# A two-layer mixer and mixture-of-experts step on one core: moved modulation quarters, later waits, reordered copies

**Profile.** One profiled execution on the slowest core, in us unless ns is written; L12 is line 12 of the kernel. 1 busy time (PEld: TensorE's weight loads), 2 busy tenths in 40 slices (PEclk: granted clock), 3 DMA queues, 4 the chain that ended last, 5 costly groups with the idle time before them and its releaser, 6 DMA issues.

```text
span 761.9 us, 9565 instructions
## 1 busy us (share of the span) xinstructions
PE 692.9 (91%) x3667; PEld 391.0 (51%) x3667; DVE 246.5 (32%) x525; ACT 142.2 (19%) x291; POOL 165.7 (22%) x221
## 2 busy tenths in 40 slices
PE   1789999999999999999889999799799989999990
PEld 0335544464555666556445454355445556666650
DVE  0201212211236232223641324455311732323346
ACT  2101000000221122122121110455211121222201
POOL 5001011011331222313110210167214112223212
PEclk9799999999997999999989999999999899999996
DMA  9999999299539999995590494903600999879842
GB/s 331 393 360 303 393 385 394 88 405 424 227 137 399 362 422 421 420 421 236 199 406 18 184 387 138 413 2 133 212 17 28 392 391 407 350 265 419 369 153 117
DMA packets 53207, 219.46 MB, mean 288 GB/s; under 512 B 13773, under 2 KB 20941, under 8 KB 33968
## 3 DMA queue, kind: packets, MB, share of 16 engines
q1 hardware_dynamic: 31520, 178.59, 58.9%
q0 software_dynamic: 9664, 23.41, 8.3%
q10 hardware_dynamic: 11984, 16.92, 6.3%
HBM read 206.53 MB, written 20.68 MB: 298 GB/s over the span
## 4 chain that ended last, share of the span: by engine, by line
PE 75%; DMA 14%; DVE 5%; issue 2%; ACT 1%; SPq 1%; POOL 0%; ACTq 0%; DVEq 0%; POOLq 0%
PE ps L1381 14%; PE ps L1295 11%; PE ps L1455 8%; PE ps L1406 7%; DMA pool<-in_mod_w 6%; PE ps L1491 5%; PE ps L1232 5%; DMA pool<-in_moe_w 4%; PE ps L1472 3%; PE ps L1626 3%; PE ps L1551 2%; PE ps L1337 2%; PE ps L1285 2%; PE ps L1609 1%; PE ps L1368 1%
## 5 line engine op out<-in xcount | busy, mean ns | idle before, releaser
L1381 PE MATMUL ps<-pool 128*64 128x256 f32 x928 | 103.6, 379 | 1.1 <-issue 1.1
L1381 PEld LDWEIGHTS ps<-pool 128*64 128x64 f32 x928 | 76.5, 137 | 30.4 <-issue 8.3
L1295 PE MATMUL ps<-pool,turned 128*128 128x512 f32 x192 | 84.6, 595 | 0.0
L1232 PE MATMUL ps<-pool,cs 128*32 128x512 f32 x384 | 48.8, 636 | 20.0 <-DMA pool<-in_mod_w 11.1
L1455 PE MATMUL ps<-turned,pool 128*128 128x384 f32 x192 | 64.8, 492 | 0.0
L1295 PEld LDWEIGHTS ps<-pool,turned 128*128 128x128 f32 x192 | 35.7, 190 | 41.3 <-issue 41.1
L1406 PE MATMUL ps<-pool 128*64 128x512 f32 x240 | 54.8, 597 | 1.8 <-DMA pool<-in_moe_w 0.7
L1455 PEld LDWEIGHTS ps<-turned,pool 128*128 128x128 f32 x192 | 36.8, 196 | 30.4 <-issue 8.9
L960 DVE SCALAR_TENSOR_TENSOR pool<-ps,pool 128x256 f32<-128x256 f32 x20 | 9.7, 484 | 112.1 <-PE ps L1381 112.1
L413 POOL TENSOR_SCALAR rstd<-ss 128x1 f32<-128x1 f32 x24 | 9.5, 395 | 157.4 <-ACT xn L579 125.3
L543 POOL TENSOR_SCALAR pool<-pool 128x384 f32<-128x384 f32 (+1 forms) x30 | 30.5, 1031 | 60.4 <-DVE pool L1155 60.3
(11 more groups left out here) (245 smaller groups left out, 912.9 us busy)
## 6 DMA issues: line engine op xcount, KB each, us to landing
pool<-in_moe_w SPq DMA_DIRECT2D x72, 1024.0 KB, 12.3
pool<-in_mod_w SPq DMA_DIRECT2D x24, 2048.0 KB, 11.0
turned<-in_moe_w SPq DMA_DIRECT2D x18, 1024.0 KB, 13.6
pool<-in_ev_w_in SPq DMA_DIRECT2D x6, 1024.0 KB, 20.3
y_rows<-pool ACTq DMA_DIRECT2D x8, 768.0 KB, 20.4
xn<-in_moe_w SPq DMA_DIRECT2D x6, 1024.0 KB, 14.9
pool<-y_rows ACTq DMA_DIRECT2D x12, 512.0 KB, 6.3
pool<-in_ev_w_in SPq DMA_DIRECT2D x2, 2048.0 KB, 22.0
```

The costliest lines, as they stand in the source:

```text
L1232: ins = mm(ps[32 * j:32 * j + 32, 7, :], cs32[:, 2 * part + c, :], w[:, c, j * 512:(j + 1) * 512], start=part + c == 0, stop=part + c == 4)
L1295: ins = mm(ps[:, 2 * t + n, :], yT[:, k, t * P:(t + 1) * P], weight(parts[k // 4], 4, D)[:, k % 4, n * 512:n * 512 + 512], start=k == 0, s ...
L1381: ins = mm(ps[m, k, 0:DE], hTe.rearrange("p (c n) -> p c n", c=DC)[:, cc, m], w[e][:, cc, :], start=cc == 0, stop=cc == DC - 1)
```

**Starting point.**

| | before |
|---|---|
| time, median of 3 runs | 768.74 us (764.72 to 770.04) |
| profiled execution: its own time, its span | 763.69 us, 761.9 us |
| TensorE (PE) busy | 692.9 us, 91% of the span |
| VectorE (DVE) busy | 246.5 us, 32% |
| ScalarE (ACT) busy | 142.2 us, 19% |
| GpSimd (POOL) busy | 165.7 us, 22% |
| moved by DMA | 219.46 MB, mean 288 GB/s |
| chain that ended last | PE 75%, DMA 14%, DVE 5% |

**Computes.**

```python
def adaln_params(cond, w, b):                      # 1024 -> 6 x 1024, for c_ctx and for c
    m = (jax.nn.silu(cond) @ w + b)[:, None, :]
    return jnp.split(m, 6, axis=-1)

for l in range(DEPTH):                             # DEPTH = 2
    sh1p, sc1p, ga1p, sh2p, sc2p, ga2p = adaln_params(c_ctx[None, :], mod_w[l], mod_b[l])
    sh1s, sc1s, ga1s, sh2s, sc2s, ga2s = adaln_params(c, mod_w[l], mod_b[l])
    hp = rms_norm(xp, norm1_g[l]) * (1.0 + sc1p) + sh1p
    hs = rms_norm(xs, norm1_g[l]) * (1.0 + sc1s) + sh1s
    if l % 2 == 0:
        op, os_ = even_mixer(hp, ...), even_mixer(hs, ...)
    else:
        # odd_project: z = h @ w_in, queries and a latent for keys and values; fourier_mix; mla_attend
        ...
        op = jnp.concatenate([fp, ap], axis=-1) @ od_w_out[j]
        os_ = jnp.concatenate([fs, a_s], axis=-1) @ od_w_out[j]
    xp = xp + ga1p * op
    xs = xs + ga1s * os_
    hp = rms_norm(xp, norm2_g[l]) * (1.0 + sc2p) + sh2p
    hs = rms_norm(xs, norm2_g[l]) * (1.0 + sc2s) + sh2s
    xp = xp + ga2p * hier_moe(hp, ...)
    xs = xs + ga2s * hier_moe(hs, ...)
y_prompt, y_sample = rms_norm(xp, final_norm_g), rms_norm(xs, final_norm_g)
```

**Change tried.** Six things are moved. The first quarter of the second modulation pair of layer 0 is multiplied after the first product of the convolution stage instead of between two tiles of `v`. The two output projections wait for the last part of their input ahead of the eighth product of the first tile only, not ahead of all. The quarter `mod1.1.1` is loaded ahead of the wait for the experts' rows, into slot 0 instead of 2, and multiplied ahead of the first transposes of layer 1; the second half of the projection `in1` goes to slot 2, and the order of the projection's products changes. In the same transition one evacuation of VectorE goes ahead of an add. In the attention VectorE copies the queries of head 1 ahead of the maxima of head 0, takes the maxima of head 1 and the queries of head 2 ahead of the sums of head 0, and copies the turned probabilities of head 9 ahead of the maxima of head 11. In layer 1 the loads into the ring's last place wait for the first gather to land instead of for the products of the first rows.

```diff
@@ -232,7 +232,7 @@
             waits, fills = [], list(count)
             for s in order:
                 used = {}
-                for o in (owner[s], owner[s + 1]) if s < NSLOT else ((("router_mm", 3 * (l + 1)), ("h_rows", 16 * TILES * (l + 1)), ("first_mm", 2 * l + 2))[0:s - NSLOT + 1]):
+                for o in (owner[s], owner[s + 1]) if s < NSLOT else ((("router_mm", 3 * (l + 1)), ("h_rows", 16 * TILES * (l + 1)), (("first_mm", 2), ("L1_gathered", 16))[l])[0:s - NSLOT + 1]):
                     used[o[:-1]] = max(used.get(o[:-1], 0), o[-1])
                 waits.append(used)
             for n in range(3 * PAIRS):
@@ -284,10 +284,14 @@
         split = len(loads)
 
         places = [expert_places(0, (6, 10, 8, 4, 0, 2, 12, 14))]
-        for i in range(2):
+        def in1_half(i, slot):
             item(f"in1.{i}", 2, od_w_in[0].rearrange("(p c) n -> p c n", c=DC)[:, 4 * i:4 * i + 4, :],
-                 (4, Z_END), ("z_mm", 6), 6 * (1 - i))
-            mod_part(1, 1, i, (10, 2)[i])
+                 (4, Z_END), ("z_mm", 6), slot)
+
+        in1_half(0, 6)
+        mod_part(1, 1, 0, 10)
+        mod_part(1, 1, 1, 0)
+        in1_half(1, 2)
         for s0 in (4, 5, 8, 9):
             owner[s0] = ("x2", TILES)
         for part, s0 in ((2, 8), (3, 4)):
@@ -392,7 +396,7 @@
                 load(n)
             experts(0)
             for n in range(split, len(loads)):
-                if n == split + 2:
+                if n == split + 3:
                     sp.wait_ge(S("y_rows2"), 32)
                 load(n)
             experts(1)
@@ -1014,9 +1018,9 @@
                 for t in range(TILES):
                     a, b = (yg[k][:, t * D:(t + 1) * D] for k in range(2))
                     dve.wait_ge(S(f"y_rows{t}"), 32 * (l + 1))
-                    link(v_.tensor_tensor(x[:, t, :], x[:, t, :], a, ALU.add))
                     if (l, t) == (0, 2):
                         norm_evacuate(1, (0,))
+                    link(v_.tensor_tensor(x[:, t, :], x[:, t, :], a, ALU.add))
                     link(v_.tensor_tensor(x[:, t, :], x[:, t, :], b, ALU.add))
                     if (l, t) == (0, 1):
                         normalise(1, (0,))
@@ -1153,13 +1157,15 @@
                 if h >= 2:
                     dve.wait_ge(S("probs_even"), h - 1)
                 v_.reciprocal(pinv[:, h % 2], psum_of[:, h % 2]).then_inc(S("pinv"), 1)
-                if h in (0, NH - 1):
-                    dve.wait_ge(S("pinv"), h + 1)
-                    if h:
-                        dve.wait_ge(S("probs_even"), h)
-                    for t in range(TILES):
-                        ins = v_.tensor_scalar(probs(h, t), probs(h, t), pinv[:, h % 2, t:t + 1], None, ALU.mult)
-                    ins.then_inc(S("probs_even"), 1)
+
+            def head_scaled(h):
+
+                dve.wait_ge(S("pinv"), h + 1)
+                if h:
+                    dve.wait_ge(S("probs_even"), h)
+                for t in range(TILES):
+                    ins = v_.tensor_scalar(probs(h, t), probs(h, t), pinv[:, h % 2, t:t + 1], None, ALU.mult)
+                ins.then_inc(S("probs_even"), 1)
 
             def probs_out(h):
 
@@ -1186,17 +1192,24 @@
 
             mod_rows(1, 2)
             head_q(0)
+            head_q(1)
             head_maxima(0)
-            head_q(1)
             for h in range(NH):
+                if h == 0:
+                    head_maxima(1)
+                    head_q(2)
                 head_sums(h)
-                if h + 1 < NH:
+                if h in (0, NH - 1):
+                    head_scaled(h)
+                if h == NH - 2:
+                    probs_out(h - 1)
+                if 0 < h < NH - 1:
                     head_maxima(h + 1)
-                if h + 2 < NH:
+                if 0 < h < NH - 2:
                     head_q(h + 2)
                 if h > 1 and h % 2:
                     pair_out(h // 2 - 1)
-                if h:
+                if h and h != NH - 2:
                     probs_out(h - 1)
             probs_out(NH - 1)
             pair_out(NH // 2 - 1)
@@ -1286,12 +1299,14 @@
                              start=cc == 0, stop=cc == DC - 1)
                 ins.then_inc(S("router_mm"), 1)
 
-            def project_out(l, parts):
+            def project_out(l, parts, last):
 
                 shift_logits(l)
                 for t in range(TILES):
                     for n in range(2):
                         for k in range(DC):
+                            if (t, n, k) == (0, 0, DC - 1):
+                                pe.wait_ge(*last)
                             ins = mm(ps[:, 2 * t + n, :], yT[:, k, t * P:(t + 1) * P],
                                      weight(parts[k // 4], 4, D)[:, k % 4, n * 512:n * 512 + 512], start=k == 0, stop=k == DC - 1)
                         ins.then_inc(S("out_mm"), 1)
@@ -1439,9 +1454,7 @@
                 for cc in range(DC):
                     ins = mm(ps[:, t, :], hT[:, cc, t * P:(t + 1) * P], weight("v", DC, 512)[:, cc, :], start=cc == 0, stop=cc == DC - 1)
                 ins.then_inc(S("v_mm"), 1)
-                if t == 1:
-                    mod_part(0, 1, 0)
-            between = {1: (0, 1, 1), 2: (0, 1, 2), 3: (0, 1, 3), 4: (0, 2, 0), 5: (0, 2, 1), 6: (0, 2, 2), 7: (0, 2, 3),
+            between = {0: (0, 1, 0), 1: (0, 1, 1), 2: (0, 1, 2), 3: (0, 1, 3), 4: (0, 2, 0), 5: (0, 2, 1), 6: (0, 2, 2), 7: (0, 2, 3),
                        8: (1, 0, 0), 9: (1, 0, 1), 10: (1, 0, 2), 11: (1, 0, 3)}
             for j in range(4):
                 if j == 1:
@@ -1475,10 +1488,10 @@
                     ins = mm(ps[:, bs, t * P:(t + 1) * P], vn[:, t, g * P:(g + 1) * P], sguT[:, g, :], start=True, stop=True)
                 ins.then_inc(S("sgu_mm"), 1)
             pe.wait_ge(S("y_conv"), 4)
-            pe.wait_ge(S("y_sgu"), 4)
+            pe.wait_ge(S("y_sgu"), 3)
             arrived(pe, "out0.0")
             arrived(pe, "out0.1")
-            project_out(0, ("out0.0", "out0.1"))
+            project_out(0, ("out0.0", "out0.1"), (S("y_sgu"), 4))
             rank_tokens(0)
             experts(0)
             def project_in(half, t):
@@ -1492,18 +1505,17 @@
                     if half:
                         ins.then_inc(S("z_mm"), 1)
 
+            mod_part(1, 1, 1)
             norm_transposes(1, (0,))
             arrived(pe, "in1.0")
             project_in(0, 0)
             norm_transposes(1, (1,))
-            mod_part(1, 1, 1)
-            project_in(0, 1)
-            norm_transposes(1, (2,))
             arrived(pe, "in1.1")
             project_in(1, 0)
-            project_in(0, 2)
-            project_in(1, 1)
-            project_in(1, 2)
+            norm_transposes(1, (2,))
+            for t in (1, 2):
+                for half in range(2):
+                    project_in(half, t)
             for part in (2, 3):
                 mod_part(1, 1, part)
 
@@ -1647,10 +1659,9 @@
                     head_probs(h - 1)
             head_probs(NH - 1)
             pair_values(NH // 2 - 1)
-            pe.wait_ge(S("o_out"), NH // 2)
             arrived(pe, "out1.0")
             arrived(pe, "out1.1")
-            project_out(1, ("out1.0", "out1.1"))
+            project_out(1, ("out1.0", "out1.1"), (S("o_out"), NH // 2))
             rank_tokens(1)
             experts(1)
 
```

**Estimate beforehand.** The prediction took TensorE, busy 91% of the span, to set the end. Its terms summed to 10.8 us, less a fifth for waits that move elsewhere: 8.7 us, giving 760.0 us, between 753.5 and 766.0 us.

**After the run.** New time over old: 0.9843, so faster.

The changed kernel takes 752.96 us, the median of four runs (750.01 to 756.38); four runs of the kernel before have a median of 767.47 us. The ratio is 0.9843 with a 95% interval of 0.9809 to 0.9876, which is 12.0 us of 767.47. Six more runs, made with the experiments, gave 754.02 us beside 766.74 us, a ratio of 0.9845 (0.9804 to 0.9887). The profiled execution takes 750.28 us with a span of 748.4 us, 13.5 us less than the span before.

The account below looks back on a forecast made before the run.

Parts of the forecast that it names:

- The first quarter and the output projections: Layer 0 start and both layers' output projections: 2.5 us from a quarter's 2.93 us weight wait, 1.9 us from projection waits.
- The transition: Between layers: 1.9 us for the quarter moved into TensorE's wait, 1.0 us for the add; 2.9 us together, before clock.
- faster first products: First sixteen products after the transition's idle time: shorter idle may give back some of 2.1 us; 0.5 us counted.
- The gather of layer 1: Layer 1 experts: TensorE's 2.9 us wait for the first gather shortens with the last place's loads held back; 1.5 us counted.
- The strongest way to the slower side: Layer 1 experts: held loads hold all behind them, weight waits cost 10 us more than the rest saves; 778 us.
- The attention: Waits for copied queries, 2.7 us in two places: 1.5 us counted at the first heads, nothing at the last heads.
- a fifth: Whole kernel: discount on the 10.8 us sum for waits that move elsewhere, leaving 8.7 us.

**Why the prediction was right in its direction and too small.**

The prediction said 760.0 us, from 753.5 to 766.0 us, that is 8.7 us less than the 768.74 us of before. Two sets of runs gave ratios of 0.9843 and 0.9845, about 12 us less. The first set's median, 752.96 us, lies half a microsecond below the stated range; the ratio applied to 768.74 us gives 756.7 us, inside it.

**The main cause.** No single move made the gain: several waits of TensorE were filled or shortened, and the kernel's end follows TensorE's line. Two parts were run alone. The later quarter at the start, with the output projections that wait only ahead of their eighth product, took 4.9 us off (ratio 0.9936, interval 0.9905 to 0.9967). The transition's part alone took 3.4 us off (0.9956, 0.9923 to 0.999). By subtraction some 3.7 us of the 12 are left for the held loads of layer 1, the attention's order and the clock, and the times don't divide them: with the held loads alone put back the kernel took 757.17 us, 1.4 us more than the whole change by the averages, which is within the noise.

The traces show what the 12 us are made of. The lines give the stretch from the first product of v to the last rows of layer 1 before, in the changed kernel and in its repeat (us, length, then the busy time of TensorE with its number of products, of its weight loads, VectorE, ScalarE and GpSimd; the clock as the third number from the end):

```profile
36.27:739.07 702.80, 671.30 (x3536) 381.85 (x3536) 227.03 (x503) 132.45 (x273) 148.78 (x194) 0.98 0.74 288
```

```profile
36.20:724.79 688.59, 664.64 (x3536) 378.95 (x3536) 227.06 (x503) 132.24 (x273) 148.54 (x194) 0.99 0.75 294
```

```profile
36.37:727.03 690.66, 668.26 (x3536) 378.92 (x3536) 226.89 (x503) 132.12 (x273) 148.56 (x194) 0.98 0.75 293
```

TensorE stands idle for 31.5 us before and for 24.0 and 22.4 us after, 7.5 to 9.1 us less. The other part is the clock: the same 3536 products take 671.3 us before and 664.6 and 668.3 us after. The mean granted clock is 0.9665 in seventeen runs of the kernel before and 0.970 in ten of the changed one; what they lack to 1.00, times the span, is 25.6 and 22.6 us. So an estimate is 9 us less idle time and 3 us of clock.

**The first quarter and the output projections: right.** The prediction counted 2.5 us for the quarter that waited 2.93 us for its load, and 1.9 us for the projections. Among eight traces the output projection of layer 0 started at 174.4 and 174.5 us with both parts old, at 172.7 us with only the quarter old, and at 169.7 to 170.9 us with both new: 2.7 us and 1.8 us by the medians. In layer 1 the wait ahead of the projection, 0.65 us, is gone: with the quarter and the projections alone moved, TensorE stands idle for 8.0 us from the heads to that projection, where it was 8.7 us before. So the sum of 4.4 us held, and the 4.9 us of the times agree with it.

**The transition: mechanism right, size a little low.** Counted were 1.9 us for the quarter moved into TensorE's wait, 1.0 us for the evacuation ahead of the add, and 0.5 us for faster first products, 3.4 us. The way from the last rows to the first projection product fell from 12.2 and 11.6 us in two traces with the old order to 10.7 to 10.9 us in six with the new, 0.7 to 1.5 us. The projection stage took 42.9, 43.5 and 43.7 us with the quarter among its products, and with the quarter in the gap 41.1 us in three traces and 39.4 us in two. The 41.1 us are the quarter's work and half a microsecond, as counted. In the two of 39.4 us the first sixteen products ran at a granted clock of 1.00, 2.4 GHz, and took 6.46 us; in the other three they took 8.16 us at a mean of 0.79 (with the transition alone moved it is 0.57 in their first 4 us), against 8.58 us at 0.75 before. So the clock gave 0.4 us in three traces and 2.1 us in two, where 0.5 us was counted. With the quarter taken out of the gap TensorE had stood 2.50 us ahead of the transposes and 1.71 us behind them, and they took 8.78 us. Both traces of the whole change are of the quicker kind, which is not enough to say that the change makes it so; TensorE's waits ahead of the products are the same in all five, 0.6 to 0.7 us and 1.71 us, and what decides is open. The Trainium skill says of TensorE's slow start, in "TensorE: Matmul & The Clock Gate", section "What's actually happening", that it is "run-variable", the same kernel showing different numbers of slow products at its start; the traces agree, for a place in the middle, with 8.16 us and 6.46 us for the same sixteen instructions behind the same order of work.

**The gather of layer 1: right cause, size a little low.** The prediction counted 1.5 us of a wait of 2.9 us, since the loads that are held back come later. The gather takes 8.5 us before, 8.1 us with the loads put back, and 3.6 to 3.9 us in four traces with the loads held; TensorE's wait for it, 2.92 and 2.51 us with the loads, is gone. The later loads cost little: in those four traces TensorE shows no wait of over 0.3 us for a weight in this stage, and waits 0.3 to 1.4 us for later gathers. The stage took 127.1, 128.1, 128.0 and 124.8 us with the old wait, and 124.3 to 125.2 us in the four traces with the new, 3.0 us less by the medians. TensorE's idle time in it is 1.9 us less by the medians (5.5, 5.0, 4.9 and 3.5 us against 2.9 to 3.9 us). The rest is the clock: in two of the three traces with a long wait it was granted at 0.50 right behind it, and TensorE's work took 1.6 us longer. In the trace of 124.8 us the gather took 5.9 us and TensorE waited 0.3 us, so the old order does not cost it in every execution. The Trainium skill says in "DMA: Bandwidth & Descriptors", section "Issuing engines are not separate DMA queues", that transfers of the scalar, sync and gpsimd engines run on the same 16 DMA engines and interleave; the gather issued by GpSimd at 8.1 us beside the loads of SyncE and at 3.8 us without them agrees. The strongest way to the slower side, experts that wait 10 us longer because all loads behind are held too, did not happen: for some 7 us the DMA engines did little but the gather, and TensorE still had weights to work on.

**The attention: too high, and the last heads gave some back.** Counted were 1.5 us for the earlier copies of queries, and nothing for the last heads. The wait at the first heads fell from 1.7 to 0.7 us. At the last heads four waits of 0.7, 0.8, 1.7 and 0.7 us stand where there were three of 1.9, 0.7 and 0.7 us, half a microsecond more. The timelines of the kernel before and of the changed one show three of them each (start, us, idle before in brackets):

```profile
535.89 0.44 PE L1596 MATMUL ps<-pool,xn 128*64 128x128 f32 x4 [1.91 <-issue]
...
539.28 0.96 PE L1582 MATMUL ps<-cst,pool 128*128 128x128 f32 x7 [0.74 <-ACT pool L713]
540.94 0.44 PE L1596 MATMUL ps<-pool,xn 128*64 128x128 f32 x4 [0.69 <-ACT pool L713]
```

```profile
525.58 0.98 PE L1594 MATMUL ps<-cst,pool 128*128 128x128 f32 x7 [0.80 <-POOL pool L547]
528.21 0.95 PE L1594 MATMUL ps<-cst,pool 128*128 128x128 f32 x7 [1.65 <-DVE pool L1175]
529.87 0.44 PE L1608 MATMUL ps<-pool,xn 128*64 128x128 f32 x4 [0.70 <-ACT pool L717]
```

So the new order is worth 0.5 us. The length of the stage from the heads to the output projection doesn't show it, since it goes with the clock: 64.5 to 67.3 us in eight traces at a mean granted clock of 0.96 to 1.00. TensorE's idle time does, as length less busy time: before, with only the quarter and the output projections moved, and with the whole change (columns as above) it is 8.7, 8.0 and 7.5 us.

```profile
478.10:543.80 65.70, 57.05 (x356) 33.26 (x352) 36.94 (x100) 33.80 (x98) 32.99 (x35) 1.00 0.43 174
```

```profile
471.20:537.80 66.60, 58.61 (x356) 33.52 (x352) 36.27 (x98) 33.81 (x98) 32.74 (x34) 0.97 0.42 170
```

```profile
467.50:532.00 64.50, 57.01 (x356) 33.17 (x352) 36.45 (x98) 33.80 (x98) 32.76 (x34) 1.00 0.44 177
```

All five traces with the new order have 7.5 us. The order wasn't run alone.

**The term that was mis-sized: the clock.** The terms for waits and moved work summed to 10.3 us, and a fifth was taken off for waits that come up elsewhere, which leaves 8.2 us; TensorE's idle time fell by 7.5 to 9.1 us. So this part held, though in part by luck: the one wait shown to come up elsewhere is the half microsecond at the last heads. The clock, counted at 0.5 us before the fifth, came to some 3 us by the estimate above, and that is most of the gap between 8.7 and 12 us. Of these 3 us the transition's first products and the gather of layer 1 give 0.4 to 2.1 us and up to 1.6 us; the rest falls in stages whose code is the same, and no run shows that the change causes it.

The place where gains could have been swallowed is the expert stage of layer 0, whose weights and gathers run on busy DMA engines: it took between 126.6 and 131.3 us in eight traces with the same work of TensorE there. Putting the first quarter back, which makes everything before it 2.6 us later, did not shorten it (131.3 us), and the quarter and the projections moved alone kept 4.9 us to the end. TensorE's idle time in it is 2.9 to 6.5 us: in some traces it waits up to 3.9 us for its first gather, which takes 4.7 to 9.6 us there, in others up to 3.4 us ahead of a later expert's gate product, with no releaser that the profile names. The granted clock adds up to 2.8 us of busy time. Why these vary is open.

**What the two first traces overstate.** The spans differ by 13.5 us, the times by 12. Part of that is routing in layer 0, whose code is the same: from the end of the output projection's routing products to the first expert it took 19.6 us before and 16.5 us after, and in the six other traces 16.0 to 19.0 us. The stretch before and the stretch after (columns as above, the clock third from the end):

```profile
226.00:245.60 19.60, 18.86 (x55) 10.67 (x54) 13.41 (x59) 2.62 (x5) 1.68 (x3) 0.68 0.99 396
```

```profile
222.10:238.50 16.40, 15.16 (x54) 8.65 (x54) 13.41 (x59) 2.63 (x5) 1.68 (x3) 0.85 0.98 410
```

The same 54 or 55 instructions ran at a mean granted clock of 0.68 in one and 0.85 in the other; a reader of these two traces alone would credit the change with 3 us that it did not make.

**What to carry to other kernels.**

When one engine carries the chain, list its waits with their releasers and fill each from work that is already loaded; such gains add up, and a discount for waits that reappear should name the wait that takes over, as the last heads here show. Where times and traces scatter, split a stage into the engine's idle and busy time: here idle time agreed within 0.1 us between traces of the attention whose lengths differed by 2 us, because only the clock had changed. Loads that are not needed soon can be held back behind a short gather at little cost, if the engine that uses them has enough in its buffers: here 7 us with little on the DMA engines but the gather bought some 2 us of TensorE's idle time. Compare stages over several traces before a gain is put down to a move, since stages with unchanged code differed by 3 to 5 us from one trace to the next.

**What was not expected of the hardware.**

In layer 1 a gather of 128 rows of 4 KB took 5.9 to 8.5 us in four traces beside weight loads and 3.6 to 3.9 us in four with the loads held back, though the loads were issued by another engine. The same order of instructions around the transition ran its first sixteen products in 6.46 us at a granted clock of 1.00 in two traces and in 8.16 us in three, at a mean of 0.79. The same products of TensorE, some 3536 of them, kept it busy for 664.6 to 671.5 us in eight traces.
